# A mixture of experts on one core: rows placed by expert size, weights loaded once into nine slots

### What is the reference?

```python
def hierarchical_moe(x, w_group, w_expert, w13, w2):
    group_prob = softmax(xf @ w_group)
    p_group, group_idx = top_k(group_prob, 1)
    in_group = (xf @ w_expert).reshape(n, 4, 8)[arange(n), group_idx[:, 0]]
    top_p, top_i = top_k(softmax(in_group), 2)
    gate = p_group * top_p / sum(top_p)
    expert_id = group_idx * 8 + top_i
    # for each of the 1024 pairs (token, expert e):
    hcat = x_row @ w13[e]                        # 1024 -> 1024
    hid = silu(hcat[:, :512]) * hcat[:, 512:]
    y_row = hid @ w2[e]                          # 512 -> 1024
    # y[token] = sum of its two y_rows, each times its gate

# a layer
h = layer_norm(ALPHA * h + mix, ln_mix_g[layer], ln_mix_b[layer])
ffn = hierarchical_moe(h, ...)
h = layer_norm(ALPHA * h + ffn, ln_ffn_g[layer], ln_ffn_b[layer])
```

### Which lines change?

The experts are ranked by their count of rows on the chip (the first four experts keep the first four places). A place has room by rank: 0 to 3 have 64 rows, 4 to 7 have 192, 8 and 9 have 128, 10 to 19 have 64, 20 to 31 have 32. The rows are worked on in 18 fixed passes of 128 rows: ten of two experts on 64 columns each, one for the second 64 rows of ranks 8 and 9, four of one expert on 128 columns ("wide"), three of four experts on 32 columns ("quad"). Each of the 96 weight parts of a layer is loaded once, in the order of first use, into nine places (the ring's six, two column buffers and a new one); a load waits for the last use of the load nine before it. What exceeds its room goes to blocks of 64 after the passes, as before. TensorE runs the down product of a pass after the gate and up products of the next. Route, experts, combine and the layer norm are one block; the route's weights are loaded early, and its logits are computed transposed.

```diff
+FIXED = 4
+BIG, SHARED, SMALL = 4, 8, 20
+MOE_SLOTS = 9
...
+    def pair(a, b):
+        rows = [(0, 64 * a, 128)] if b == a + 1 else [(0, 64 * a, 64), (64, 64 * b, 64)]
+        return Pass(rows, [(0, 64, a), (64, 64, b)])
+    def wide(i):
+        return Pass([(0, WIDE_ROWS + 128 * i, 128)], [(0, 128, BIG + i)])
+    def quad(i):
+        return Pass([(0, QUAD_ROWS + 128 * i, 128)], [(32 * q, 32, SMALL + 4 * i + q) for q in range(4)])
+    out = [pair(0, 1), pair(2, 3)]
+    for i in range(4):
+        out += [pair(SHARED + 2 + i, BIG + i), wide(i), quad(i) if i < 3 else pair(14, 15)]
+    return out + [pair(SHARED, SHARED + 1), Pass([(0, SECOND_ROWS, 128)], [(0, 64, SHARED), (64, 64, SHARED + 1)]),
+                  pair(16, 17), pair(18, 19)]
...
+def weight_uses():
+    out = []
+    for p in range(NP + 1):
+        if p < NP:
+            out += [(r, part, ("first_half", "up")[part], p) for part in range(2) for _, _, r in PASSES[p].tiles]
+        if p:
+            out += [(r, 2, "down", p - 1) for _, _, r in PASSES[p - 1].tiles]
+    return out
...
+        phys = ([K.ring[:, (n0 + i) % RING, :] for i in range(RING)] +
+                [K.OT[:, :, :].rearrange("p a n -> p (a n)"), more[:, :], K.HT[:, :, :].rearrange("p a n -> p (a n)")])
...
+            def _(sp):
+                for m in range(RING, 3 * NE):
+                    r, part = LOADS[m]
+                    if r not in expert and len(expert) == FIXED:
+                        sp.wait_ge(*V.at("order"))
+                    if r not in expert:
+                        expert[r] = sp.value_load(X.order[0:1, r:r + 1], min_val=0, max_val=NE - 1)
+                    if m % MOE_SLOTS == MOE_SLOTS - 1 and m < MOE_SLOTS:
+                        sp.wait_ge(*E.at("logits"))
+                    if m >= MOE_SLOTS:
+                        sp.wait_ge(*B.passed(*LAST_USE[m - MOE_SLOTS]))
+                    src, k, w = expert_load(K, l, expert[r], part)
+                    sp.dma_start(slots(r, part), src).then_inc(own[m % MOE_SLOTS], 16)
...
             def _(pe):
+                pe.wait_ge(K.route_landed, 32 * (l + 1))
+                for k in range(KD):
+                    for half in range(2):
+                        mm = pe.matmul(ps[0][64 * half:64 * half + EG, 0:256], K.route_w[:, k, :],
+                                       K.HT[:, k, 256 * half:256 * half + 256], start=k == 0, stop=k == KD - 1)
...
+                for p in range(NP):
+                    tiles = PASSES[p].tiles
+                    weights_landed(tiles, 0, "first_half", p)
+                    B.gate_up(pe, tiles, 0, slots)
+                    if p:
+                        B.turn_hidden(pe, p - 1)
+                    B.turn(pe, p + 1)
+                    weights_landed(tiles, 1, "up", p)
+                    B.gate_up(pe, tiles, 1, slots)
+                    if p:
+                        weights_landed(PASSES[p - 1].tiles, 2, "down", p - 1)
+                        B.down(pe, p - 1, PASSES[p - 1].tiles, slots)
```

More of the change, by code:

```diff
@@ L1255, in delta_net, with __init__, expert_passes, weight_order @@
             stage_dn_recurrence(K, {"M": M, "GL": GL}, z_rows)
+class Pass:
+    def __init__(self, rows, tiles):
+        self.rows, self.tiles = rows, tiles
+def expert_passes():
+    def pair(a, b):
[10 more added lines that the diff above has]
+                  pair(16, 17), pair(18, 19)]
+PASSES = expert_passes()
+NP = len(PASSES)
+def weight_uses():
[6 more added lines that the diff above has]
+    return out
+def weight_order():
+    loads, last = [], {}
+    for r, part, point, p in weight_uses():
+        if (r, part) not in last:
+            loads.append((r, part))
+        last[(r, part)] = (point, p)
+    return loads, [last[x] for x in loads]
+LOADS, LAST_USE = weight_order()
+LOAD_AT = {x: m for m, x in enumerate(LOADS)}
 def plan_experts(K, l):
[L1261 to L1267, removed]
+    K.w.loads += [expert_load(K, l, r, part) for r, part in LOADS[:RING]]
+    K.w.loads += [None] * (3 * NE - RING)
 def expert_load(K, l, e, i):
@@ L1310, in clear_block_rows @@
     eng.dma_start(X.xs[ROWS:, :], zeros[:, 0:D]).then_inc(X.cleared, 16)
[L1311 to L1319, removed]
-    nc, ps, A = K.nc, K.ps, K.A
-    n = f"route{l}"
+    for row in range(OVER_ROWS, ROWS, 2 * P):
+        eng.dma_start(X.ys[row:row + 2 * P, :].rearrange("(p b) d -> p (b d)", p=P), zeros[:, 0:2 * D]).then_inc(X.cleared, 16)
@@ L1323, in stage_route, with stage_experts @@
+def stage_experts(K, X, l, sems, g_dram, b_dram):
+    nc, ps, A = K.nc, K.ps, K.A
+    n0 = K.w.used
+    assert K.w.issued == n0 + RING, "the first weights are on their way"
+    tt, EG = range(NT), NGRP + NE
+    own = [nc.alloc_semaphore(f"experts{l}_landed_{i}") for i in range(MOE_SLOTS)]
+    extra_landed = [nc.alloc_semaphore(f"experts{l}_extra_landed_{i}") for i in range(6)]
+    last = NP + EXTRA // 2
     with ExitStack() as mem:
         def sb(name, shape, dt=F32):
-            return mem.enter_context(nc.sbuf_tensor(f"{n}_{name}", shape, dt))
@@ L1326, in stage_route @@
-        w = sb("w", [P, KD, NGRP + NE])
+            return mem.enter_context(nc.sbuf_tensor(f"experts{l}_{name}", shape, dt))
+        B = BlockRows(K, X, sems, mem, f"experts{l}")
+        more = sb("slot", [P, SLOT])
+        gb = sb("gb", [P, 2, D])
+        lgT = sb("logits_t", [100, 256])
         lg = sb("lg", [P, NT, 8])
@@ L1341, in stage_route @@
         both = sb("both", [P, NT, NE])
[L1342 to L1348, removed]
+        pre = sb("pre", [P, NT, NE])
+        pos = sb("pos", [P, NT, NE])
         W = sb("W", [P, NT, NE])
-        pick = sb("pick", [P, 2, NT, NE])
+        ten = sb("per_expert", [P, 12, NE])
+        at_least = sb("at_least", [P, 4, NE])
@@ L1351, in stage_route @@
+        more_cmp = sb("over_cmp", [P, NE, 8])
         dest = sb("dest", [P, NT, 2])
-        ecmp = sb("ecmp", [P, EXTRA, NE])
         eb = sb("eb", [P, EXTRA + 1])
[L1354 to L1357, removed]
[3 rows of a table removed]
-        logits = ps[0][:, 0:NT * (NGRP + NE)].rearrange("p (t c) -> p t c", t=NT)
+        st = sb("st", [P, NT, 2, 6])
@@ new lines, in stage_experts @@
+        mv = sb("mv", [P, NT, 2])
+        rs = sb("rs", [P, NT])
+        tot, key, place, base, cap, delta, over, nx, xe, jump, one, tmp = (ten[:, i, :] for i in range(12))
+        low, pick = W, B.y[:, 0:2 * NT * NE].rearrange("p (j t e) -> p j t e", j=2, t=NT)
+        square = B.y[:, :].rearrange("p (a b) -> p a b", a=NE)
+        ecmp = B.y[:, 0:EXTRA * NE].rearrange("p (a b) -> p a b", a=EXTRA)
+        Y0 = K.OT[:, :, :].rearrange("p (t a) n -> p t (a n)", t=NT)
+        Y1 = more[:, :].rearrange("p (t n) -> p t n", t=NT)
@@ new lines, in stage_experts, with slots @@
+        phys = ([K.ring[:, (n0 + i) % RING, :] for i in range(RING)] +
+                [K.OT[:, :, :].rearrange("p a n -> p (a n)"), more[:, :], K.HT[:, :, :].rearrange("p a n -> p (a n)")])
+        assert len(phys) == MOE_SLOTS
+        K.w.issued = K.w.used = n0 + 3 * NE
+        for i in range(RING):
+            m = max(m for m in range(3 * NE) if m % MOE_SLOTS == i)
+            K.w.free[n0 + 3 * NE - RING + i] = B.passed(*LAST_USE[m])
+        def slots(r, part):
+            return phys[LOAD_AT[(r, part)] % MOE_SLOTS].rearrange("p (k n) -> p k n", k=4)
@@ new lines, in landed @@
+        def landed(m):
+            if m < RING:
+                return K.w.landed_at(n0 + m)
+            i = m % MOE_SLOTS
+            return own[i], 16 * (m // MOE_SLOTS + (i >= RING))
+        E, S, V = K.steps("route", pe=["logits", "turned", "rank", "count"], act=["cols", "ex", "ed", "ln", "rs"],
+                          dve=["pad", "one", "cols", "lg0", "lg1", "el0", "el1"] + [f"gm{t}" for t in tt] + [f"gi{t}" for t in tt] +
+                          ["gf", "mask", "low", "masked", "el3"] + [f"v{t}" for t in tt] + [f"i{t}" for t in tt] +
+                          ["idx", "hot0", "hot1", "both", "exd", "dv", "sm", "rs", "e1", "re", "g0", "g1",
+                           "zero", "k1", "k2", "k3", "tot", "pos", "key", "cmp", "place", "base", "least", "wide", "second",
+                           "cap0", "cap1", "cap", "d0", "d1", "delta", "over", "ocmp", "nx", "xe", "xb", "j0", "j1", "jump",
+                           "W0", "ge64", "W1", "gecap", "gj", "W", "p0", "p1", "r0", "r1", "rows",
+                           "hot", "numbered", "sorted", "order", "ecmp", "eb", "clip", "nxt", "ei"] + [f"scaled{t}" for t in tt] +
+                          [f"{x}{t}" for t in tt for x in ("b", "c", "st0", "st1", "mv")] + [f"m{t}" for t in tt] + [f"n{t}" for t in tt])
@@ new lines, in stage_experts, with has_rows, blocks @@
+        logits = [ps[b][:, 0:2 * EG].rearrange("p (t c) -> p t c", t=2) for b in (1, 4)]
+        ranks = ps[2][:, 0:NT * NE].rearrange("p (t e) -> p t e", t=NT)
+        counts = ps[3][:, 0:NT * NE].rearrange("p (t e) -> p t e", t=NT)
+        def has_rows(j, n):
+            return 2 * j < n
```

(196 more changed lines are left out.)

355 lines of the change are left out of this document (168 added, 187 removed), and 2 rows, old and new, of the table dve.

### What does the profiler show before the change?

One profiled execution on the slowest core, in us unless ns is written; L12 is line 12 of the kernel. 1 busy time (PEld: TensorE's weight loads), 2 busy tenths in 40 slices (PEclk: granted clock), 3 DMA queues, 4 the chain that ended last, 5 costly groups with the idle time before them and its releaser, 6 DMA issues. The chain is left out here.

```text
span 4570.0 us, 40791 instructions
## 1 busy us (share of the span) xinstructions
PE 3679.0 (81%) x14655; PEld 1952.9 (43%) x14655; DVE 1139.0 (25%) x2243; ACT 776.1 (17%) x1508; POOL 284.6 (6%) x291
## 2 busy tenths in 40 slices
PE   5897985877749765878776596888999889689998
PEld 3346843332324433333332354556444445356443
DVE  1325531000020552000001204545100210555102
ACT  1312320111100220111100204223100010423100
POOL 0015300000000010000000002100000000210000
PEclk9998996999979666999998797878799999789999
DMA  4325115999953012999998221000011103100121
GB/s 161 129 109 202 45 58 227 428 428 428 387 199 146 38 31 94 388 428 428 428 428 333 83 56 33 25 1 0 18 47 45 37 32 69 41 17 0 37 74 37
DMA packets 170021, 708.16 MB, mean 155 GB/s; under 512 B 58852, under 2 KB 61410, under 8 KB 140352
## 3 DMA queue, kind: packets, MB, share of 16 engines
q1 hardware_dynamic: 149104, 620.36, 34.6%
q10 hardware_dynamic: 12240, 57.15, 3.1%
q0 software_dynamic: 8576, 29.26, 1.8%
HBM read 651.03 MB, written 59.63 MB: 156 GB/s over the span
## 5 line engine op out<-in xcount | busy, mean ns | idle before, releaser
L1566 PE MATMUL banks<-weight_ring,experts_xT 128*64 128x512 f32 x2368 | 592.1, 658 | 166.2 <-DMA weight_ring<-in_moe_w 163.9
L1566 PEld LDWEIGHTS banks<-weight_ring,experts_xT 128*64 128x64 f32 x2368 | 208.6, 151 | 547.7 <-issue 547.7
L2255 PE MATMUL banks<-weight_ring,cols 128*128 128x512 f32 (+1 forms) x928 | 366.4, 556 | 20.6 <-PEq L2463 14.6
L1584 PE MATMUL banks<-weight_ring,experts_hT 128*64 128x512 f32 x1184 | 269.3, 607 | 37.3 <-issue 35.3
L2255 PE MATMUL banks<-cols,weight_ring 128*128 128x512 f32 x672 | 293.1, 597 | 3.4 <-PEq L220 1.9
L2255 PEld LDWEIGHTS banks<-weight_ring,cols 128*128 128x128 f32 x928 | 168.6, 193 | 216.6 <-issue 216.4
L1606 DVE TENSOR_TENSOR experts_hid<-banks,experts_hid 128x512 f32<-128x512 f32 x37 | 25.6, 692 | 790.6 <-ACT experts_hid L1594 790.6
L2255 PE MATMUL banks<-weight_ring 128*128 128x512 f32 x480 | 207.0, 593 | 4.6 <-PEq L2478 2.7
L2255 PEld LDWEIGHTS banks<-cols,weight_ring 128*128 128x128 f32 x672 | 128.3, 192 | 163.1 <-issue 163.0
L1584 PEld LDWEIGHTS banks<-weight_ring,experts_hT 128*64 128x64 f32 x1184 | 99.1, 140 | 182.6 <-issue 182.6
L592 PE MATMUL banks<-cols,weight_ring 128*128 128x512 f32 x384 | 170.9, 607 | 0.0
(11 more groups left out here) (408 smaller groups left out, 4509.1 us busy)
## 6 DMA issues: line engine op xcount, KB each, us to landing
weight_ring<-in_moe_w SPq DMA_DIRECT2D x222, 2048.0 KB, 19.5
weight_ring<-in_w_in SPq DMA_DIRECT2D x16, 2048.0 KB, 7.8
weight_ring<-in_w_ada SPq DMA_DIRECT2D x12, 2048.0 KB, 12.5
experts_xin<-block_rows_in ACTq DMA_DIRECT2D x39, 512.0 KB, 15.6
block_rows_out<-experts_y ACTq DMA_DIRECT2D x37, 512.0 KB, 10.2
weight_ring<-in_a_w_in SPq DMA_DIRECT2D x8, 2048.0 KB, 10.7
block_rows_in<-cols ACTq DMA_DIRECT2D x6, 2048.0 KB, 19.7
weight_ring<-in_kv_w SPq DMA_DIRECT2D x4, 2048.0 KB, 15.1
```

The costliest lines, as they stand in the source:

```text
L1566: mm = pe.matmul(bank[r, :], self.xT[:, 4 * part + k, r], slots(q, part)[:, k, c:c + 512], start=part == k == 0, stop=part == 1 and k == 3)
L1584: mm = pe.matmul(self.out[c][r, :], self.hT[:, f, r], slots(q, 2)[:, f, c * 512:c * 512 + 512], start=f == 0, stop=f == 3)
L2255: mm = pe.matmul(ps[i % 8][0:u.shape[0], 0:u.shape[1]], u.lhs(w, k), u.rhs(w, k), start=k == 0, stop=k == u.kd - 1)
```

### How long did it take before?

| what | value |
|---|---|
| time, median of 3 (lowest, highest) | 4572.52 us (4569.25, 4572.70) |
| profiled execution: time, span | 4571.8 us, 4570.0 us |
| mean granted TensorE clock | 0.881 |
| busy PE / PEld / DVE / ACT / POOL | 3679.0 / 1952.9 / 1139.0 / 776.1 / 284.6 us |
| DMA moved | 708.16 MB, mean 155 GB/s |
| DMA in the 40 slices of 114 us, slices 8 to 11 and 18 to 21 | 428 428 428 428 and 428 428 428 428 GB/s (counted from 1) |

### What happened to the run time?

The kernel now needs 2.9% more time.

The changed kernel takes 4701.94 us (median of 8 runs, 4698.26 to 4709.71) against 4569.43 us for the kernel before beside it: 1.0293 times as long, 95% interval 1.0281 to 1.0304, so slower by about 132 us. The profiled execution's span is 4703.5 us. The forecast was 4435 us, in a range of 4395 to 4520 us.

The account below looks back on a forecast made before the run. Weight loads were taken to bound the kernel where the change acts. First layer's experts +26 us, second's -134 us and 30 us off around them made -138 us, so 4435 us, range 4395 to 4520 us.

Parts of the forecast that it names:

- Loading each part once takes 30 loads, about 160 us, from the second layer: Second layer's experts: only this layer loads weights twice, so single loading saves about 160 us there and nothing in the first.
- The weights' queue stands idle some 16 us after each quad: Experts' passes: the next load waits for a wide pass's down product; about 75 us less what row traffic fills.
- 508 us for the first layer from first hidden product to last output: Experts of a layer put at 508 us: 26 us longer in the first layer, 134 us shorter in the second.
- 15 us saved by filling three more places during the route: Route before the experts: three more weight slots fill during it, saving 15 us a layer.
- 15 us off each layer for route, combine and norm: Outside the passes: fewer block boundaries, cheaper logits and overlapped statistics, against added ranking steps, estimated at 15 us off each layer.
- the forecast of the other side: End of both layers: counts exceed room by rank; four unprefetched overflow pairs at about 50 us each give about 4635 us.

### Why was the prediction wrong?

The main cause of the 132 us is that the new order of work lets the DMA engines stand idle in the experts' passes, for 157 us a layer where it was 20 us in the first. In the first layer, which had no weights to save, the passes grew from 505 to 655 us; in the second, which had five pairs of blocks to save, they came down only from 666 to 655 us. From the first layer's first hidden product to its last output, 482 us before and 629 us after, the transfers themselves took nearly as long as before (484 against 477 us); the other 140 of the 147 us are idle time.

- *Loading each part once takes 30 loads, about 160 us, from the second layer.* The count came true: 192 loads in place of 222, and no block beyond the room of its expert. The saving was eaten by the new waits.
- *The wait for the next pass's rows* is the step that was missing; the forecast put it at nothing. The kernel before needed these rows a whole gate and up product after their load was issued; the changed one needs them after half of it, and issues the load no earlier. Rows landed 15.1 us after the issue at the median, so TensorE waited 75 us in the middle of the passes of the first layer, against 7.6 us before. With only the load of the rows issued as soon as their buffer was free, the time fell by 103 us, to 4598 us, and the experts' passes by 57 and 50 us a layer. This is shown.
- *The weights' queue stands idle some 16 us after each quad (a pass of four experts) and 6 to 9 us before it, about 75 us less what row traffic fills; 508 us for the first layer from first hidden product to last output.* The mechanism and the single gaps were right; the deductions were not. With the rows' load early and TensorE turning the rows late, the gaps were 18 us and 7 to 8 us, and the stretch took 574 us, 66 us more than forecast. The forecast had added 26 us to 482 us, after 15 us saved by filling three more places during the route; so it counted on 41 us of idle time and took about 34 us off the 75 us for row traffic. The DMA engines were idle for 92 us in that stretch, with row traffic counted as busy. Nor did the 15 us show: the engines were busy for 482 us, against 477 us before.
- *That the number of places matters* is shown by a tenth place: it gave 35 and 40 us a layer when the rows were early, 23 and 26 us when they were late. Together the two edits gave 180 us, and 106 and 34 us apart, so the two delays feed each other: a place comes free only when TensorE gets to its last use.
- *What is left.* With early rows and ten places the kernel took 4522 us; the first layer's passes are still 58 us longer than before the change. The DMA engines are idle there for 73 us, against 20 us before, which is 53 of the 58 us. What would remove it is open: no run had more places or another order of loads. TensorE also runs 18 passes in the first layer instead of 16 (busy for 448 us in the changed kernel, against 400 us before), and no run tells what that adds.
- *15 us off each layer for route, combine and norm* fell short of what was measured: 28 us in the first layer and 13 us in the second, 41 us against 30.
- *Not foreseen elsewhere:* 20 us in the second layer's mixer. With combine and norm in the experts' block nothing issued the next weights early any more, and a small load of parameters then stood behind them; issuing the weights after the gathers brought the 20 us back (4682 us). Another 13 us before the first layer's norm are seen only in the trace: TensorE's longest wait for VectorE's `k_decay` there grew from 9.2 to 21.6 us. The change clears more rows ahead of that stretch, but no run tested it, and the cause stays open.
- *The range* was built on experts with more rows than their room as the main risk. None had more, and the forecast of the other side, 4635 us through such extra blocks, named the wrong road to a slower kernel: the real one leads through waits that existed with every count within its room.

### What carries over to other kernels?

Fewer bytes help a stage bound by transfers only as long as the queue stays fed: 14% fewer weight loads came out slower because each load had to wait for a place, and each place for a TensorE that was itself waiting. When work is moved earlier within a pass, look at who issues its inputs and when: here the rows' use moved half a gate and up product earlier and their load did not, and issuing the load earlier was worth 103 us. With places refilled in order, walk through the load that waits for the last part of the longest-held item, and count everything that TensorE does before it. Take nothing off such a gap for other traffic unless that traffic is due in the gap: here 92 us of idle time were measured where 41 us were counted.

### What did the runs show of the hardware?

In the changed kernel's first layer a load of rows (0.5 MB, or two of 0.25 MB) landed in 3.3 us at the least, 15.1 us at the median and 19.1 us at the most. The loads are issued on ACT's queue, most of them right behind the store of an output. Those that landed in 3.3 to 4.5 us were issued while the weights' queue was dry; with weights of 2 MB each in flight from SP's queue most took 14 to 17 us. With the rows' load ahead of the store instead of behind it the median was 10.3 us. The Trainium skill's page DMA: Bandwidth & Descriptors says, under Issuing engines are not separate DMA queues, that transfers from different issuing engines run on the same 16 engines and interleave; the trace agrees, with 4.5 us for 0.5 MB behind a store while the weights' queue was dry (issued at 837.26 us) and 16.2 us with weights in flight (issued at 1024.03 us).

After a wait of 13.5 us that ended at 943.62 us TensorE's matmuls of a quad followed each other by 0.85 us, then by 0.43 us from about 947 us on. The granted clock was 0.50 from 943.6 to 946.1 us and 1.00 from 947.0 to 951.9 us: half and full speed (1.2 and 2.4 GHz). Over the experts' stretch it was 0.83 in the changed kernel and 0.93 before, and 0.88 with early rows and ten places. So a lower granted clock goes with the waits, and no run separated what each of them costs.
